# Block 1's gate products as seven block products, in half units between the attention steps

## The edit

Each gate unit becomes seven block products of 4 weight tiles by 128 tokens and 2 column tiles, in two pieces: `gatesN` (four terms) and `gatesN_end` (three). The eight pieces stand ahead of the scores of steps 0, 1, 3, 5, 7, 8, 10 and 12 in place of the 16 tiles of steps 0 to 12. VectorE makes the four weight sums of a unit (one buffer for all units, so each unit's sums follow the last product of the unit before it), and joins the terms by seven operations; of four copies a unit by ScalarE one is left. Token sums of the layer are kept for the gates, so they and some tables move in SBUF, and a load of norm rows waits for the last gate piece.

```diff
-GATES1 = spread(1, 1, 1, 1, 1, 1, 1, 1, 1, 2, 2, 2, 1, 0, 0)
+GATE_SEVENS = order("gates0", "gates1", "gates2", "gates3")
+GATES1 = [("gates0",), ("gates0_end",), (), ("gates1",), (), ("gates1_end",), (), ("gates2",), ("gates2_end",), (), ("gates3",), (), ("gates3_end",), (), ()]
...
-    **{f"gate{n}": ("gate", n + 1) for n in range(2 * KT)}, o_turn0=("oT", 1), o_turn1=("oT", 2),
+    **{name: ("qkv_copied", 7 + n) for n, name in ((n, name) for name, n in GATE_COPIES.items() if name not in GATE_SEVENS)},
+    **{part: ("gate", 7 * n + count) for name, n in GATE_SEVENS.items() for part, count in ((name, 3), (f"{name}_end", 7))}, o_turn0=("oT", 1), o_turn1=("oT", 2),
...
-                else:
-                    pool.wait_ge(*f["x"].by(0))
+                pool.wait_ge(*f["full"].by(l, JOBS1[l]["gates3_end"] + 1))
                 pool.dma_start(norm_rows, a["ln_mix"][l * P:(l + 1) * P, :].rearrange("p (n d) -> p n d", n=2)).then_inc(f["norm_rows"].sem, 16)
...
+                    if name in GATE_SEVENS:
+                        pe.wait_ge(*landed(c, 0))
+                        terms = ((of_weights(0, 0), of_tokens(0, 0)), (of_weights(0, 1), of_tokens(1, 0)),
+                                 (of_sums(1), of_token_sums(1)), (of_sums(2), of_token_sums(2)))
+                    else:
+                        terms = ((of_sums(0), of_token_sums(0)), (of_sums(3), of_tokens(1, 1)), (of_weights(1, 1), of_token_sums(3)))
+                    for j, (weight, token) in enumerate(terms):
+                        if name in GATE_SEVENS and j == 2:
+                            pe.wait_ge(*gates_summed(l, 4 * GATE_SEVENS[name] + 4))
+                        for m in range(2):
+                            at = j * SEQ + m * P
+                            mm = product([(pair(J, name)[:, at:at + P], weight(m, k), token(k)) for k in range(KT // 2)])
+                    mm.then_inc(f["full"].sem, 1)
...
+                    for part in parts:
+                        if part == 0:
+                            dve.wait_ge(*landed(c, 0))
+                            before = "dv1_end" if n == 0 else f"{list(GATE_SEVENS)[n - 1]}_end"
+                            dve.wait_ge(*f["full"].by(l, J[before] + 1))
+                            v.tensor_tensor(gate_weights(0), of(0, 1), of(1, 1), ALU.add).then_inc(qkv["summed"].sem, 1)
+                        elif part == 1:
+                            v.tensor_tensor(gate_weights(2), of(0, 0), of(0, 1), ALU.subtract).then_inc(qkv["summed"].sem, 1)
...
+                    if half == name:
+                        dve.wait_ge(*f["qkv_copied"].by(l, 6 + GATE_COPIES[name] + 1))
+                        join(place(1, 1), first, group[:, 2])
+                        join(place(0, 0), first, group[:, 1])
+                        dve.wait_ge(*f["gate"].by(l, 7 * n + 1))
+                        join(place(1, 0), place(1, 1), group[:, 3])
+                    else:
+                        dve.wait_ge(*f["full"].by(l, J[half] + 1))
+                        join(place(0, 1), place(1, 1), group[:, 0])
+                        dve.wait_ge(*f["gate"].by(l, 7 * n + 4))
+                        join(place(1, 1), place(1, 0), group[:, 0])
+                        join(place(0, 1), place(0, 1), group[:, 1])
+                        dve.wait_ge(*f["gate"].by(l, 7 * n + 5))
+                        join(place(1, 0), place(1, 0), group[:, 2], ALU.subtract)
+
+                def gate_work(i):
+
+                    sevens = list(GATE_SEVENS)
+                    for name in GATES1[i]:
+                        if name[:5] == "gates":
+                            merge_gates(name)
+                    for at, parts in ((i, (0, 1)), (i - 1, (2, 3))):
+                        for name in GATES1[at] if at >= 0 else ():
+                            if name[-4:] == "_end" and name != f"{sevens[-1]}_end":
+                                sum_gate_weights(sevens[GATE_SEVENS[name[0:6]] + 1], parts)
+
+                sum_gate_weights(list(GATE_SEVENS)[0], range(4))
                 for i in range(MAPS1 + 1):
...
                     elif i > 0:
                         weigh_pair(i - 1)
+                    gate_work(i)
```

More of the change, by code:

```diff
@@ L131, in ended @@
     return [part for name in names for part in (name, f"{name}_end")]
-GATES1 = spread(1, 1, 1, 1, 1, 1, 1, 1, 1, 2, 2, 2, 1, 0, 0)
+GATE_SEVENS = order("gates0", "gates1", "gates2", "gates3")
+GATES1 = [("gates0",), ("gates0_end",), (), ("gates1",), (), ("gates1_end",), (), ("gates2",), ("gates2_end",), (), ("gates3",), (), ("gates3_end",), (), ()]
+GATE_COPIES = order(*[name for names in GATES1 for name in names if name[-4:] != "_end"])
+GATE_UNIT = {name: int(name[5:]) if name[:5] == "gates" else int(name[4:]) // 4 for name in GATE_COPIES}
 QKV = ("dq0", "dq1", "dk0", "dk1", "dv0", "dv1")
@@ L146 @@
     "cq_turn", "ckv_turn", "uq0", "uq1", "ukv0", "ukv1", "q_turn0", "q_turn1", "k_turn0", "k_turn1",
-    *attention_order(MAPS1, GATES1, "gate"),
+    *attention_order(MAPS1, GATES1, ""),
     "branch_b0", "o_turn0", "o_turn1", "branch_b1", "branch_a0", "branch_a1", "mix_P1", "mix_P6", "mix_P5", "mix_P3", "mix_P7", "mix_P4",
@@ L275, in build @@
         rope_tmp = view(74, 4 * HEADS * HALF_ROPE, "p (n h c) -> p n h c", n=4, h=HEADS)
-        past = view(94, HALVES * GROUPS1)
-        block_delta = view(94.5, BLOCK_ROWS * HEADS)
-        block_tables = view(95, 2 * BLOCK_ROWS * HEADS + 1)
+        past = view(72, HALVES * GROUPS1)
+        block_delta = view(72.5, BLOCK_ROWS * HEADS)
+        block_tables = view(73, 2 * BLOCK_ROWS * HEADS + 1)
         reached = [place.rearrange("p (c k) -> p c k", c=4) for place in (view(56, 4 * MAP), x_rows[:, 0:4 * MAP])]
@@ L287, in build @@
         angle = view(71, 6 * HALVES * HALF_ROPE, "p (n h c) -> p n h c", n=6, h=HALVES)
-        qkv_tokens = [view(kb, KT * SEQ, "p (j k t) -> p j k t", j=4, k=KT // 2) for kb in (85, 64)]
+        layer_tokens = view(89, KT * SEQ, "p (j k t) -> p j k t", j=4, k=KT // 2)
+        gate_first = view(84, SEQ)
         qkv_terms = view(22, 4 * SEQ, "p (j n) -> p j n", j=4)
@@ L383, in build @@
                     latent=2, latent_sq=4, latent_rs=2, latent_n=4, cqT=3, ckvT=2, q_rows=2, kv_rows=4, rope_tmp=16,
-                    kcat=4, q_rot=4, qT=2, kT=2, qkv_copied=6, o_sq=4, o_rs=1, o_n=2, oT=2 + 8 * MIX_PAIRS,
-                    bias_rows=BIAS_JOBS, gate=16, sigmoid=17, m_tmp=2, mT=4, mix=11, ln_stats=8, ln_aggr=4, ln_rs=4, ln_n=4, x=4,
+                    kcat=4, q_rot=4, qT=2, kT=2, qkv_copied=6 + len(GATE_COPIES), o_sq=4, o_rs=1, o_n=2, oT=2 + 8 * MIX_PAIRS,
+                    bias_rows=BIAS_JOBS, gate=7 * len(GATE_SEVENS), sigmoid=17, m_tmp=2, mT=4, mix=11, ln_stats=8, ln_aggr=4, ln_rs=4, ln_n=4, x=4,
                     norm_rows=32, turned_x=4, ple_loaded=32, ple_rows=2, ple_sig=2, embedded=4)
@@ L510, in qkv_summed, with gates_summed, gate_weights @@
         def qkv_summed(l, count):
-            return qkv["summed"].by(0, (4 + 4 * len(QKV_SEVENS[0])) * l + count)
+            return qkv["summed"].by(0, (4 + 4 * len(QKV_SEVENS[0]) + 4 * len(GATE_SEVENS)) * l + count)
+        def gates_summed(l, count):
+            return qkv_summed(l, 4 + 4 * len(QKV_SEVENS[l]) + count)
+        def gate_weights(j):
+            return extra[2 + j // 2][:, j % 2 * GEMM // 4:(j % 2 + 1) * GEMM // 4].rearrange("p (k m c) -> p k m c", k=KT // 2, m=2)
         def qkv_joined(l, count):
@@ L642, in _ @@
                     pool.wait_ge(*once["bias"].by(0))
-                    pool.wait_ge(*f["full"].by(0, JOBS1[0]["dv1_end"] + 1))
-                else:
-                    pool.wait_ge(*f["x"].by(0))
+                pool.wait_ge(*f["full"].by(l, JOBS1[l]["gates3_end"] + 1))
                 pool.dma_start(norm_rows, a["ln_mix"][l * P:(l + 1) * P, :].rearrange("p (n d) -> p n d", n=2)).then_inc(f["norm_rows"].sem, 16)
@@ L1022, in of_token_sums @@
                     def of_token_sums(j):
-                        return lambda k: qkv_tokens[l][:, j, k, :]
+                        return lambda k: layer_tokens[:, j, k, :]
                     for half, terms in ((name, ((of_weights(0, 0), of_tokens(0, 0)), (of_weights(0, 1), of_tokens(1, 0)),
@@ L1040, in qkv_products, with gate_products, of_weights, of_sums @@
                         mm.then_inc(f["full"].sem, 1)
+                def gate_products(name, w):
+                    def of_weights(i, kk):
+                        return lambda m, k: w[:, kk * KT // 2 + k, (2 * m + i) * P:(2 * m + i + 1) * P]
+                    def of_sums(j):
+                        return lambda m, k: gate_weights(j)[:, k, m, :]
+                    def of_tokens(kk, h):
+                        return lambda k: xT[:, kk * KT // 2 + k, h * P:(h + 1) * P]
+                    def of_token_sums(j):
+                        return lambda k: layer_tokens[:, j, k, :]
+                    if name in GATE_SEVENS:
[11 more added lines that the diff above has]
```

(71 more changed lines are left out.)

## The computation

```python
z = h @ w_in                       # h: 256 x 1024
dq, dk, dv, cq, ckv, kr, gl = jnp.split(z, IN_SPLIT_IDX, axis=-1)
o_a = _diff_attention(...)         # 8 heads, two maps each
o_b = _mla(...)                    # 8 heads, one map each
g = jax.nn.sigmoid(gl + b_gate)    # gl: 256 x 2048, the gates
g_a, g_b = g[..., :D_MODEL], g[..., D_MODEL:]
m = g_a * (o_a @ w_branch_diff) + g_b * (o_b @ w_branch_mla)
return m @ w_out
```

## Baseline

| | before |
|---|---|
| median of three runs | 3091.69 us (3091.17 to 3092.77) |
| profiled execution | 3091.24 us, span 3089.5 us |
| TensorE busy | 3053.5 us (99%) |
| VectorE busy | 1440.8 us (47%) |
| ScalarE busy | 486.1 us (16%) |
| granted TensorE clock, mean | 0.998 |
| chain that ended last, by engine | PE 95%, DVE 3%, POOL 1%, ACT 1% |

### Profiler output for the unedited kernel

One profiled execution on the slowest core, in us unless ns is written; L12 is line 12 of the kernel. 1 busy time (PEld: TensorE's weight loads), 2 busy tenths in 40 slices (PEclk: granted clock), 3 DMA queues, 4 the chain that ended last, 5 costly groups with the idle time before them and its releaser, 6 DMA issues.

```text
span 3089.5 us, 80656 instructions
## 1 busy us (share of the span) xinstructions
PE 3053.5 (99%) x36584; PEld 2625.7 (85%) x36584; DVE 1440.8 (47%) x2838; ACT 486.1 (16%) x1192; POOL 53.8 (2%) x87
## 2 busy tenths in 40 slices
PE   9999999999999999999998999999999999999998
PEld 7886894978699999999998967898995976999894
DVE  4454556544401110111014565767555565677655
ACT  1240110042111111111111101211110101121110
POOL 0000000000000000000000000000000000000000
PEclk9999999999999999999999999999999999999999
DMA  6524443432799999999996444435344444434442
GB/s 248 184 94 163 167 172 146 179 137 102 289 424 418 426 426 427 426 427 426 426 426 264 163 157 181 162 137 182 146 164 174 166 157 168 175 137 164 164 163 89
DMA packets 63101, 714.21 MB, mean 231 GB/s; under 512 B 7568, under 2 KB 9232, under 8 KB 11888
## 3 DMA queue, kind: packets, MB, share of 16 engines
q1 hardware_dynamic: 59040, 700.48, 57.6%
q0 software_dynamic: 1152, 8.02, 0.7%
q10 hardware_dynamic: 2768, 3.70, 0.5%
HBM read 709.29 MB, written 1.05 MB: 230 GB/s over the span
## 4 chain that ended last, share of the span: by engine, by line
PE 95%; DVE 3%; POOL 1%; ACT 1%; issue 0%; DMA 0%; POOLq 0%; SPq 0%; DVEq 0%; ACTq 0%
PE psum L702 29%; PE psum L816 20%; PE psum L913 16%; PE psum L836 10%; PE psum L923 8%; PE psum L1531 2%; PE psum L1218 1%; PE psum L943 1%; PE psum L979 1%; POOL statistics L620 1%; PE psum L881 1%; PE psum L1379 1%; PE psum L740 1%; PE psum L736 1%; PE psum L1050 1%; PE psum L888 0%
## 5 line engine op out<-in xcount | busy, mean ns | idle before, releaser
L702 PE MATMUL psum<-arena,weight_ring 128*128 128x128 f32 (+1 forms) x5312 | 720.2, 297 | 0.0
L702 PEld LDWEIGHTS psum<-arena,weight_ring 128*128 128x128 f32 x5312 | 680.6, 192 | 32.1 <-issue 4.1
L913 PE MATMUL psum<-arena,weight_ring 128*64 128x80 f32 x14336 | 530.4, 233 | 0.3 <-issue 0.3
L913 PEld LDWEIGHTS psum<-arena,weight_ring 128*64 128x64 f32 x14336 | 510.3, 137 | 6.7 <-issue 6.5
L2054 DVE TENSOR_TENSOR arena<-arena,psum 128x80 f32<-128x80 f32 x224 | 53.4, 238 | 689.8 <-ACT arena L1597 689.8
L923 PE MATMUL psum<-arena,weight_ring 128*64 128x80 f32 x7168 | 281.7, 233 | 1.4 <-issue 1.4
L816 PE MATMUL psum<-weight_ring,arena 128*128 128x128 f32 x2400 | 276.2, 275 | 0.0
L816 PEld LDWEIGHTS psum<-weight_ring,arena 128*128 128x128 f32 x2400 | 272.0, 192 | 0.0
L923 PEld LDWEIGHTS psum<-arena,weight_ring 128*64 128x64 f32 x7168 | 263.1, 137 | 1.7 <-issue 1.7
L702 PE MATMUL psum<-weight_ring,arena 128*128 128x256 f32 (+4 forms) x892 | 200.3, 384 | 0.0
L702 PEld LDWEIGHTS psum<-weight_ring,arena 128*128 128x128 f32 x892 | 160.7, 190 | 36.8 <-issue 15.0
(11 more groups left out here) (356 smaller groups left out, 2967.5 us busy)
## 6 DMA issues: line engine op xcount, KB each, us to landing
weight_ring<-in_experts SPq DMA_DIRECT2D x224, 1536.0 KB, 13.1
weight_ring<-in_ffn_up SPq DMA_DIRECT2D x44, 2048.0 KB, 7.7
weight_ring<-in_second_wide SPq DMA_DIRECT2D x42, 2048.0 KB, 7.8
weight_ring<-in_first_wide SPq DMA_DIRECT2D x34, 2048.0 KB, 8.3
weight_ring<-in_ffn_down SPq DMA_DIRECT2D x20, 2048.0 KB, 7.7
weight_ring<-in_dense_up SPq DMA_DIRECT2D x11, 2048.0 KB, 7.7
weight_ring<-in_dense_down SPq DMA_DIRECT2D x5, 2048.0 KB, 7.5
weight_ring<-in_ffn_down SPq DMA_DIRECT2D x4, 1024.0 KB, 5.2
```

What stands on the lines that cost most here:

```text
L702: m = pe.matmul(o, lhs, rhs, start=i == 0, stop=i == len(terms) - 1)
L913: mm = pe.matmul(psum[g * STRIP:(g + 1) * STRIP, q % 4, m * CAP:(m + 1) * CAP], w[:, m, k, g * STRIP:(g + 1) * STRIP], chosen[:, k, :], st ...
```

## Expected

The prediction took TensorE to bound the attention steps: 37 us of waits a layer, less 4.6 for products and about 6 at the attention's end, net 27, 54 for both layers, giving 3146 us, range 3130 to 3158.

## Timing with the edit

Run time went up by 2.5%.

| | before | after |
|---|---|---|
| median | 3092.23 us (3091.17 to 3093.4, 4 runs) | 3169.8 us (3167.44 to 3170.38, 4 runs) |
| span of the profiled execution | 3089.5 us | 3168.6 us |
| granted TensorE clock, mean | 0.998 | 0.985 |
| TensorE busy | 3053.5 us | 3074.9 us |
| VectorE busy | 1440.8 us | 1497.0 us |

The kernel became slower by 77.6 us: ratio 1.0249, 95% interval 1.0232 to 1.0267. The forecast was 54 us slower, and the time lies above its range.

What follows compares the result with a forecast made beforehand.

Steps and rivals of the forecast that it cites:

- the joins would stall TensorE: Attention steps: joins come behind softmax work while TensorE wants their PSUM pair; five waits of some 4.5 us, 22.8 a layer.
- the five places that were meant: Scores 4, 6, 9, 11 and the second half of unit 2, where TensorE was to wait some 4.5 us each.
- The first turn and what follows it: First turn in a layer's attention and the work after it: TensorE was to wait 2.7 us.
- the split weight sums would stall it: Last two sums of units 1 to 3 come a step later, behind softmax work: waits of 5.1, 3.3 and 3.4 us.
- the products would save 4.6 us a layer: Gate units: seven products take 12.70 us where four tiles took 13.8; 1.1 us saved a unit, 4.6 a layer.
- TensorE would keep its speed: Unstated assumption in the attention: a unit's 112 matmuls priced at the 12.70 us they take elsewhere, with no clock term.
- about 6 us would come back at the end of the attention: TensorE, read as waiting from 207.87 us for the last softmax map, would do half a unit there: about 6 us back.
- The other way that was named: VectorE's idle half swallows sums and joins; both layers gain 4.6 and 6 us, ending near 3071 us; faster: chance 0.05.

## Afterwards

### Why the prediction was right in direction and wrong in size

The main cause of the loss: TensorE, which had waited 0.9 us in a layer's attention, now waits 29.6 us for VectorE, and runs part of its matmuls at the lower level of its clock because of these pauses. Attention grew from 85.83 to 124.39 us in layer 0 and from 85.87 to 124.04 in layer 1, 76.7 us of the 79.1 between the two spans. The forecast was 54 us more, 3146 us in a range of 3130 to 3158; measured were 77.6 more, 3169.8. The step that failed most is the speed of TensorE: no term stood for a lower clock, and it came to about 14.4 us of busy time a layer.

- **That the joins would stall TensorE: right in the mechanism, and the near hit is partly luck.** A gate piece holds its PSUM pair until VectorE has joined its terms, the pair is wanted by the fourth job after it, and the joins stood behind 3.7 us of softmax work. Five waits of 22.8 us together were forecast; the trace has, in the five places that were meant, 3.48, 4.47, 4.42, 5.24 and 4.42 us, 22.0 together. But the terms of the forecast, 3.7 us of softmax work and 1.1 to 1.5 of joins less about 1 that TensorE works through, give 3.8 to 4.2 us a place, 19 to 21 together, and not the 4.5 that was used. In the wait of 4.47 us the softmax work took 3.94 us with the short gaps between its operations, the joins 1.46, and TensorE worked through 0.97. The first turn and what follows it were to wait 2.7 us, and waited 2.27 and 0.51. That the place in VectorE's order is the cause was shown by moving the joins ahead of the softmax work with all work kept: the waits for joins fell from 22.8 to 0.3 us in layer 0 and the kernel took 3134.0 us in place of 3169.8, with VectorE as busy (66.5 us a layer) as before the move.
- **That the split weight sums would stall it: right in kind, too large.** Forecast were 11.8 us a layer, measured 4.5. Part of the rest lay hidden: the work ahead of these waits ran slow, at 5.47, 4.06 and 3.94 us for 32 matmuls in units 1 to 3, where 32 at the upper clock took 3.74 with the joins moved ahead, and so TensorE reached its waits later. These three make 2.3 of the 7.3 us; the remainder was not traced. With the sums of units 1 to 3 left out and unit 0's used in their place the kernel took 3153.0 us, 16.8 less; with that and the joins ahead, 3109.7, 60.1 less, where the joins ahead alone gave 35.8. So both are causes, and together they cost more than the sum of the two single gains, 52.6.
- **That the products would save 4.6 us a layer: right, as near as the runs show.** With the joins ahead and those sums left out TensorE's busy time in the stretch was 80.94 us against 84.94 before in layer 0, and 82.31 against 84.97 in layer 1, at a granted clock of 0.98 and 0.96.
- **That TensorE would keep its speed: wrong, and the larger error.** Every matmul was priced at the upper level of the clock. The stretch before showed a granted clock of 1.00, with TensorE never idle for more than 0.83 us; after, it was 0.85. The first drop, from 1.00 to 0.79, follows a pause of 2.27 us and one of 0.51 us shortly after; scores after a pause of 4.47 us took 0.81 us where 0.43 is the price, half speed, and 48 matmuls took 8.52 us in place of 5.36, at a mean granted clock of 0.64, between the two levels of 1.2 and 2.4 GHz, while VectorE was idle, so its traffic cannot have slowed them. The busy time of layer 0 was 94.76 us where 84.94 less 4.6 is 80.3: an estimate of 14.4 us. When TensorE was given repeated work to fill the pauses, the granted clock was 0.99 and 1.00, the 48 matmuls took 5.62 us, and the kernel took 3152.1 us. So with the clock kept up the kernel gets back 17.7 us (3169.8 less 3152.1), net of what the repeated work cost. Of the rest of the 14.4 us a layer, part had lain under waits, as in the slow first halves above; the split was not measured. The Trainium skill, TensorE: Matmul & The Clock Gate, in its section Part 1: The HAM clock gate, says that the array's throttled state is the default and that activity releases it; by that rule a pause makes later work dear too, and the trace agrees (0.85 against 1.00). The Trainium skill, TensorE: Matmul & The Clock Gate, in its section A second HAM failure mode: psum-queue depth-cycling, tells of a kernel whose small pauses between groups of matmuls at the PSUM banks make the clock oscillate; here too the clock fell and rose between groups of matmuls (0.81 us for the scores after a wait, 0.43 for later ones), though the waits before the slow groups were mostly 2.3 to 5.2 us long.
- **That about 6 us would come back at the end of the attention: wrong.** The chain of waits of the kernel before shows VectorE and ScalarE from 207.87 to 213.96 us, and it was read as TensorE waiting. TensorE did its last gate tile there, a turn and values, and waited 0.83 us in all: the chain names what ended last, not who was idle. In TensorE's order of time, before the change:

```profile
208.26 3.62 PE L702 MATMUL psum<-arena,weight_ring 128*128 128x256 f32 x16
...
213.96 0.52 PE L740 MATMUL psum<-identity,arena 128*128 128x128 f32 x3 [0.83 <-DVE arena L2295]
```

The sum was 37 us of waits, less 4.6 of products and 6 at the end, 27 a layer. Measured in layer 0: 28.7 us of waits more and 9.8 of busy time, which splits into 4.6 less for products and 14.4 more for the clock if the products saved what was forecast; 38.5 in all. The two errors that made it too small (the clock left out, 14.4; the credit at the end, 6) outweighed the waits that were put some 7 us too long (37 for 29.6). Of the 2.4 us that lie outside the attentions, the stretch ahead of the first is 0.6 us shorter and the one behind the second 3.0 longer; the cause was not pursued. The other way that was named, that VectorE's idle half takes the sums and joins without a wait and the kernel ends near 3071 us, did not come about: VectorE was busy for 66.47 of 124.39 us in layer 0, and TensorE still waited 29.6 us for it.

### What to carry to other kernels

Before work moves from a bound engine to an idle one, walk through the idle engine's order and ask what it holds back: half of VectorE was idle here, but its joins stood behind work that had to wait for TensorE, and the PSUM pairs behind the joins. Put the operations that free a buffer ahead of those that only prepare the next step; here that got back 35.8 of the 77.6 us, and the kernel stayed some 42 us slower than before the change. And when a change puts pauses into a TensorE that had next to none (up to 5.2 us each here), price part of the matmuls behind them at the lower clock as well.

### What the runs showed of the hardware that was not expected

Doing more took less time: 283 matmul records more a layer, all repeated work, made the kernel 17.7 us shorter (3169.8 to 3152.1), because the granted clock went from 0.85 to 0.99. And single pauses differ: with the joins ahead and the sums of units 1 to 3 left out, pauses of 1.7 to 2.7 us before the turns remained and the granted clock was still 0.98 and 0.96. In layer 0 one of 2.69 us was followed by 64 matmuls in 8.72 us, those of 2.41 and 2.25 us by as many in 7.31 and 7.41, and one of 2.66 us by 48 in 5.52, as fast as the 48 of unit 0 that follow no pause.
